# First stage of a hybrid decoder block: order of the DMA queues and of the projection units, and the place of a small matmul

## The diff under test

It does seven things. The DMA of `gbc` is issued right after x block 0, ahead of `ident`; `sgc` and `lamv` go behind the first ten blocks. The GpSimd queue waits for x block 0 before it issues the three weight DMAs. The units of the first head run in the order K0 K1 K2 Q0 Q1 Q2 K3 Q3, then V0 to V3, then K and V of the other blocks in turn. The schedule begins at block 8 and gives up to 8 quanta a block where it gave 6. The two small products behind `lam` move from the end of the stage on VectorE to its 24th step. The matmul of the mixing matrix's row sums and the eight VectorE operations that read it move from the head of the attention to the head of the gate stage, where they take the first two places of the bank table. The first head's PV no longer waits for them. Declarations of semaphores and of `ones` (now kept for the whole kernel) are left out of the diff.

```diff
@@ -117,17 +117,20 @@
 def first_units():
-    return [u for i in range(4) for u in (i, 8 + i, 12 + i)] + [u for i in range(4, 8) for u in (i, 12 + i)]
+    return [0, 1, 2, 8, 9, 10, 3, 11] + [12, 13, 14, 15] + [u for i in range(4, 8) for u in (i, 12 + i)]
 def first_schedule():
-    done, out = 0, []
+    units, done, out = first_units(), 0, []
     for t in range(NB):
         groups = max(0, (t - 2) // 4)
-        ready = 24 * min(groups, 4) + 16 * max(0, groups - 4)
-        done = min(done + 6, ready)
+        ready = 0
+        while ready < NPROJ and (units[ready] % 4 + 4 * (4 <= units[ready] < 8 or units[ready] >= 16)) < groups:
+            ready += 1
+        if t >= 8:
+            done = min(done + 8, 8 * ready)
         out.append(done)
     return out
...
@@ -135,7 +138,8 @@
 def psum_uses():
     order, filled = [0, 1, 2, 3, 7, 4, 5, 6], [0] * 8
-    units = [("vb", hf, s) for hf in range(2) for s in range(NOWN)]
+    units = [("rw", hf) for hf in range(2)]
+    units += [("vb", hf, s) for hf in range(2) for s in range(NOWN)]
     units += [("za",) + x for x in tiles()]
     for n, x in enumerate(tiles()):
         units.append(("u",) + x)
...
@@ -266,6 +270,7 @@
         s_mask_c = semaphore("s_mask_c")
         s_bias = semaphore("s_bias")
         s_lamv = semaphore("s_lamv")
+        s_sgc = semaphore("s_sgc")
         s_gbc = semaphore("s_gbc")
         s_x = [semaphore("s_x%d" % i) for i in range(NX)]
         s_wqkv = [[semaphore("s_w%s%d" % (c, i)) for c in "kqv"] for i in range(2)]
...
@@ -391,11 +394,11 @@
             e = nc.sync
             for t in range(NB):
                 if t == 1:
+                    e.dma_start(out=gbc[:], in_=ng_d[:].partition_broadcast(128)).then_inc(s_gbc, 16)
                     e.dma_start(out=ident[:], in_=ident_d[:, :]).then_inc(s_const, 16)
-                    e.dma_start(out=sgc[:], in_=sgc_d[:, :]).then_inc(s_const, 16)
-                    e.dma_start(out=gbc[:], in_=ng_d[:].partition_broadcast(128)).then_inc(s_gbc, 16)
+                if t == NX:
+                    e.dma_start(out=sgc[:], in_=sgc_d[:, :]).then_inc(s_sgc, 16)
                     e.dma_start(out=lamv[:], in_=lam_d[:].partition_broadcast(128)).then_inc(s_lamv, 16)
-                if t == NX:
                     e.dma_start(out=trim[:], in_=tri_d[:, :]).then_inc(s_mask_c, 16)
                     e.dma_start(out=bias[:], in_=bias_d[:, :]).then_inc(s_bias, 16)
                 if t >= NX:
...
@@ -447,6 +450,8 @@
                                 "(dc p) c -> p dc c", p=128)).then_inc(s_wh[n % NWB], 16)
             v_ones(0)
+
+            e.wait_ge(s_x[0], 16)
             pair_weights(0)
             e.wait_ge(s_hta, NOWN)
...
@@ -560,7 +565,6 @@
                 p, (G, j, which, c0, c1, i_d) = STEPS[n]
                 if n == 0:
                     e.wait_ge(s_vones, 2)
-                    e.wait_ge(s_c3, 1)
                 elif n == FIRST[p]:
                     e.wait_ge(s_vones, 4)
                     e.wait_ge(s_pev, evicted(p, 19))
...
@@ -576,7 +580,7 @@
                 if PVS[n + 1] > PVS[n]:
                     mm.then_inc(s_pv, 1)
-            e.wait_ge(s_const, 32)
+            e.wait_ge(s_const, 16)
             sched = first_schedule()
             for t in range(NB):
                 transposes(t)
...
@@ -584,13 +588,6 @@
                     quantum(0, k)
             for k in range(sched[-1], NQUANTA):
                 quantum(0, k)
-
-            e.wait_ge(s_wsb, 1)
-            e.wait_ge(s_pev, NPROJ // 2)
-            e.wait_ge(s_pea, NPROJ // 2)
-            for hf in range(2):
-                mm = e.matmul(bank(4 + hf), lhsT=ones[:], rhs=wsb[:, 4 * hf:4 * hf + 4, :], start=True, stop=True)
-            mm.then_inc(s_rw, 1)
             qk(0)
             for n in range(NSTEPS):
                 p = STEPS[n][0]
...
@@ -624,6 +621,12 @@
             e.wait_ge(s_exp, NSTEPS)
             e.wait_ge(s_pev, evicted(NH - 1, NPROJ - 1))
+
+            e.wait_ge(s_wsb, 1)
+            for hf in range(2):
+                b = ready(("rw", hf))
+                e.matmul(bank(b), lhsT=ones[:], rhs=wsb[:, 4 * hf:4 * hf + 4, :], start=True, stop=True
+                         ).then_inc(s_full[b], 1)
             for hf in range(2):
                 e.wait_ge(s_wh[hf], 32)
                 for s in range(NOWN):
...
@@ -906,6 +909,13 @@
                     normalize(i - 2)
                 if 0 <= i - 3 < NB and (i - 3) % 2 == 1:
                     evict(i - 3)
+                if i == 24:
+                    e.wait_ge(s_lamv, 16)
+                    e.scalar_tensor_tensor(out=junkp[:, 0:64], in0=lamv[:, 0:64], scalar=1.0, in1=lamv[:, 64:128], op0=ALU.mult,
+                                           op1=ALU.mult, accum_out=lamw[:, 0:1]).then_inc(s_lamp, 1)
+                    e.wait_ge(s_lamp, 1)
+                    e.scalar_tensor_tensor(out=junkp[:, 0:64], in0=lamv[:, 128:192], scalar=1.0, in1=lamv[:, 192:256],
+                                           op0=ALU.mult, op1=ALU.mult, accum_out=lamw[:, 1:2]).then_inc(s_lamp, 1)
                 units = sched[i - 4] // 8 if i >= 4 else 0
                 for k in range(done, units):
...
@@ -918,27 +928,16 @@
             e.wait_ge(s_hta, NOWN)
-            e.wait_ge(s_lamv, 16)
-            e.scalar_tensor_tensor(out=junkp[:, 0:64], in0=lamv[:, 0:64], scalar=1.0, in1=lamv[:, 64:128], op0=ALU.mult,
-                                   op1=ALU.mult, accum_out=lamw[:, 0:1]).then_inc(s_lamp, 1)
-            e.wait_ge(s_lamp, 1)
-            e.scalar_tensor_tensor(out=junkp[:, 0:64], in0=lamv[:, 128:192], scalar=1.0, in1=lamv[:, 192:256],
-                                   op0=ALU.mult, op1=ALU.mult, accum_out=lamw[:, 1:2]).then_inc(s_lamp, 1)
             e.wait_ge(s_lame, 1)
             then_next(e.tensor_tensor(out=lamw[:, 4:5], in0=lamw[:, 3:4], in1=lamw[:, 2:3], op=ALU.subtract))
             then_next(e.tensor_scalar(out=neglam[:], in0=lamw[:, 4:5], scalar1=-LAM_INIT, scalar2=None, op0=ALU.add))
-            e.wait_ge(s_const, 32)
+            e.wait_ge(s_sgc, 16)
             then_next(e.tensor_scalar(out=sgc[:], in0=sgc[:], scalar1=1.0 - LAM_INIT, scalar2=None, op0=ALU.mult))
             e.wait_ge(s_c2, 80)
             e.tensor_tensor(out=wsb[:], in0=wst[:], in1=tri01[:, :].unsqueeze(1).to_broadcast([128, 8, 128]),
                             op=ALU.mult).then_inc(s_wsb, 1)
-            e.wait_ge(s_rw, 1)
-            for g in range(8):
-                ins = e.scalar_tensor_tensor(out=c3[:, g, :], in0=bank(4 + g // 4)[:, g % 4 * 128:(g % 4 + 1) * 128],
-                                             scalar=lnb[:, g:g + 1], in1=c3[:, g, :], op0=ALU.mult, op1=ALU.add)
-            ins.then_inc(s_c3, 1)
             piece = NPIECES
             for n in range(NSTEPS):
                 p = STEPS[n][0]
...
@@ -971,6 +970,14 @@
             s1v = lst[:, 0:32].rearrange("p (s t) -> p s t", t=2)
             s2v = lst[:, 32:64].rearrange("p (s t) -> p s t", t=2)
             mean, var, istd, tmp = lst[:, 64:80], lst[:, 80:96], lst[:, 96:112], lst[:, 112:128]
+
+            for hf in range(2):
+                b, used = USE[("rw", hf)]
+                e.wait_ge(s_full[b], used + 1)
+                for g in range(4 * hf, 4 * hf + 4):
+                    ins = e.scalar_tensor_tensor(out=c3[:, g, :], in0=bank(b)[:, g % 4 * 128:(g % 4 + 1) * 128],
+                                                 scalar=lnb[:, g:g + 1], in1=c3[:, g, :], op0=ALU.mult, op1=ALU.add)
+                ins.then_inc(s_empty[b], 1)
             for hf in range(2):
                 for s in range(NOWN):
                     c1 = 2 * s + hf
```

More of the change, by code:

```diff
@@ L219, in build_nc @@
         epsc = sbuf(es, "epsc", [128, 1], F32)
+        ones = sbuf(es, "ones", [128, 128], BF16)
         with es1:
@@ L243, in build_nc @@
             tri01 = sbuf(es1, "tri01", [128, 128], F32)
-            ones = sbuf(es1, "ones", [128, 128], BF16)
             trim = sbuf(es1, "trim", [128, 128], BF16)
@@ L304, in build_nc @@
         s_wsb = semaphore("s_wsb")
-        s_rw = semaphore("s_rw")
-        s_c3 = semaphore("s_c3")
         s_vbs = semaphore("s_vbs")
```

## What the kernel has to compute

```python
h = rms_norm(x, norm_g)                      # x: (4, 4096, 1024) f32
q, k, v, z_a, u, v_b, z_b, g_a, g_b = split(h @ w_in)      # 9 sections of 1024
lam = exp(sum(lam_q1*lam_k1)) - exp(sum(lam_q2*lam_k2)) + lam_init
o = diff_attention(q, k, v, lam, alibi_slopes)             # 8 heads, 2 maps each, causal
y_a = rms_norm(o, subln_g) * (1 - lam_init) * silu(z_a)
# branch B, chunks of 128 positions, 8 groups of 128 channels:
vn = layer_norm(gelu(v_b), ln_g, ln_b)
mixed = tril(w_s) @ vn + b_s          # the ln_b part is (row sums of tril(w_s)) * ln_b
y_b = gelu(u) * mixed * silu(z_b)
merged = sigmoid(g_a) * (y_a @ w_a) + sigmoid(g_b) * (y_b @ w_b)
out = rms_norm(x + merged @ w_out, final_g)
```

## Where the time went without the edit

| | |
|---|---|
| median of three runs | 1342.26 us (1339.61 to 1343.51) |
| the profiled execution: its time, its span | 1340.3 us, 1339.1 us |
| PE / ACT / DVE busy, share of the span | 92% / 53% / 42% |
| spans of the cores | 1332.6 to 1339.1 us |

### Its profile

One profiled execution on the slowest core, in us unless ns is written; L12 is line 12 of the kernel. 1 busy time (PEld: TensorE's weight loads), 2 busy tenths in 40 slices (PEclk: granted clock), 3 DMA queues, 4 the chain that ended last, 5 costly groups with the idle time before them and its releaser, 6 DMA issues.

```text
span 1339.1 us, 27350 instructions; the slowest of 8 cores (1332.6 to 1339.1 us)
## 1 busy us (share of the span) xinstructions
PE 1233.5 (92%) x9886; PEld 682.9 (51%) x9886; DVE 565.4 (42%) x1041; ACT 712.5 (53%) x1131; POOL 132.3 (10%) x184
## 2 busy tenths in 40 slices
PE   1687999999999999999898979999999999999997
PEld 1454566566566456456464644444555444444443
DVE  3583223323422422533435467840347521233367
ACT  4585777777777777667565564433333211111143
POOL 1001001002001101101011151000000001101000
PEclk9798999999999999999999967999999999999999
DMA  9854000002100000400000072224235204175024
GB/s 214 248 150 49 1 2 2 1 2 27 23 1 2 1 1 2 49 1 2 1 2 1 2 92 36 32 32 57 38 81 110 48 1 63 50 140 63 1 80 173
DMA packets 64193, 63.05 MB, mean 47 GB/s; under 512 B 2880, under 2 KB 53440, under 8 KB 64064
## 3 DMA queue, kind: packets, MB, share of 16 engines
q0 software_dynamic: 49920, 25.17, 15.6%
q1 hardware_dynamic: 14144, 36.12, 8.5%
HBM read 78.06 MB, written 8.39 MB: 65 GB/s over the span
## 4 chain that ended last, share of the span: by engine, by line
PE 81%; ACT 6%; issue 4%; DVE 4%; DMA 4%; POOL 1%; ACTq 0%; DVEq 0%; POOLq 0%
PE psall L621 29%; PE psall L555 13%; PE psall L516 12%; PE psall L522 9%; PE psall L539 9%; ACT sb_P L753 5%; PE psall L632 4%; PE psall L683 4%; DMA sb_wV<-w_in 4%; POOL sb_P L472 1%; DVE sb_KT L858 1%; PE psall L648 1%; PE psall L658 1%; PE psall L488 0%; ACT sb_junk L695 0%
## 5 line engine op out<-in xcount | busy, mean ns | idle before, releaser
L753 ACT ACTIVATE sb_P<-psall,sb_bias 128x256 bf16<-128x256 f32 (+3 forms) x696 | 498.9, 749 | 209.8 <-PE psall L539 206.1
L555 PE MATMUL psall<-sb_V,sb_P 128*128 128x130 bf16 x3192 | 278.8, 223 | 40.5 <-ACT sb_P L753 21.9
L621 PE MATMUL psall<-sb_hT_own,sb_wh 128*128 128x512 bf16 x1280 | 294.5, 379 | 0.0
L555 PEld LDWEIGHTS psall<-sb_V,sb_P 128*128 128x128 bf16 x3192 | 207.9, 98 | 125.2 <-issue 84.0
L621 PEld LDWEIGHTS psall<-sb_hT_own,sb_wh 128*128 128x128 bf16 x1280 | 123.3, 98 | 139.9
L539 PE MATMUL psall<-sb_QT,sb_KT 64*128 64x512 bf16 (+3 forms) x1060 | 181.9, 341 | 0.0
L780 ACT ACTIVATE sb_tA<-psall 128x512 bf16<-128x512 f32 x96 | 57.3, 597 | 219.4 <-PE psall L621 219.3
L472 POOL TENSOR_TENSOR sb_P<-sb_P,sb_trim 128x256 bf16<-128x256 bf16 x128 | 89.0, 696 | 608.5 <-ACT sb_P L753 608.4
L861 DVE CAST sb_V<-psall 128x512 bf16<-128x512 f32 x58 | 40.1, 692 | 161.9 <-PE psall L522 161.9
L539 PEld LDWEIGHTS psall<-sb_QT,sb_KT 64*128 64x128 bf16 x1060 | 50.8, 93 | 88.7 <-issue 47.5
L858 DVE CAST sb_KT<-psall 128x512 bf16<-128x512 f32 x62 | 42.8, 690 | 110.0 <-PE psall L516 110.0
(11 more groups left out here) (119 smaller groups left out, 1009.1 us busy)
## 6 DMA issues: line engine op xcount, KB each, us to landing
sb_xt<-x SPq DMA_DIRECT2D x32, 512.0 KB, 15.8
sb_wh<-w_in POOLq DMA_DIRECT2D x24, 512.0 KB, 11.5
sb_o_n<-x SPq DMA_DIRECT2D x8, 512.0 KB, 10.3
sb_YA<-x SPq DMA_DIRECT2D x8, 512.0 KB, 11.0
out<-sb_o_n SPq DMA_DIRECT2D x16, 256.0 KB, 2.1
out<-sb_YA SPq DMA_DIRECT2D x16, 256.0 KB, 2.2
sb_wK<-w_in POOLq DMA_DIRECT2D x4, 512.0 KB, 11.1
sb_wQ<-w_in POOLq DMA_DIRECT2D x4, 512.0 KB, 13.2
```

The lines of the kernel that those rows point to most:

```text
L555: mm = e.matmul(reg, lhsT=P[n % NP][:, m, i * 128:(i + 1) * 128], rhs=V[p % 2][:, NOWN * which + j, :], start=first, stop=False, skip_grou ...
L621: mm = e.matmul(bank(b), lhsT=wt[:, dc, c4 * 128:(c4 + 1) * 128], rhs=srcT[:, dc, tg * 512:(tg + 1) * 512], start=(dc == 0), stop=(dc == 7))
L753: ex = e.activation(out=P[n % NP][:, :, a:b], in_=S[:, :, a:b], func=AF.Exp, scale=0.125, bias=bias[:, col:col + 1])
```

## A guess before measuring

It took the first stage as serial, bound by DMA bytes for 17 blocks, then by the engines at 2.05 to 2.4 us a block. Terms 14 + 5 - 2 = 17 us won gave 1325 us, range 1318 to 1334 us.

## On the chip

Change in run time: -1.0%.

The changed kernel takes 1328.8 us against 1341.8 us of the kernel before beside it: ratio 0.990, 95% interval 0.9885 to 0.9914, so 13 us less. In a few runs, one of the changed kernel's four (1491.68 us) and two of the five of the last experiment among them, the cores of one die ran at a lower clock and the time was far longer; the ratios leave these runs out. The prediction was 1325 us with a range of 1318 to 1334 us.

A forecast was written before the change was run, and what follows sets the result against it.

The forecast's parts named there:

- the forecast's first point: First stage: V goes behind all K and Q of the own blocks, so TensorE's 11.6 us wait for V weights should vanish.
- Block 1 comes some 8 us earlier: Start of the first stage: the change lets block 1, which reached ScalarE only at 17.5 us, come some 8 us earlier.
- The first 17 blocks last to about 50 us: First stage: bytes stay and DMA engines are full, so the first 17 blocks last to about 50 us, an estimate.
- the byte estimate: First stage: the first 17 blocks' end, about 50 us, estimated from their share of the full DMA engines' rate.
- the 50 and 85 us forecast: First stage: the first 17 blocks last to about 50 us, and block 31 is transposed at some 85 us.
- the sum: First stage, last 14 blocks: 2.05 us each, or up to 2.4 with 8 quanta and a transposition: 29 to 34 us.
- The 14 us of the first stage: First stage: block 31 transposed at some 85 us in place of 99.3, about 14 us won.
- The end of the stage: Before the first PV: without waiting for the row sums it could start at about 109 us, not 114.0: 5 us won.
- The gate stage: Gate stage, from 817 us: row sums cost TensorE about 1 us, their missed bank about another: 2 us lost.
- The rival in which V lands after TensorE wants it: First stage: later weights land after 55 us, TensorE stands as long as before; about 1347 us; chance of slower 0.02.

The follow-up runs named there:

- the last experiment: The changed kernel with only lamv moved behind block 31 and the two lambda products at the end of VectorE's stage: 1324.06 us, ratio 0.9881.

## Afterwards

### Why the prediction was right, and where it was off

The changed kernel took 1328.8 us and the kernel before 1341.8 us; 1325 us was predicted, within 1318 to 1334 us.

- **The main cause of the 13 us is that V's units stand behind all K and Q of the own blocks, with the schedule that goes with it.** This was the forecast's first point, and it held. With the order of units and the schedule alone, the kernel took 1333.1 us (ratio to before 0.9942, 7.8 us), TensorE's wait for the V weights (7.0 to 11.7 us over the cores) was gone, and block 31's transposes came 6.2 us earlier. The rest of the 13 us is the row sums, below. The order and the pace of 8 quanta were not told apart. With everything changed but these two, the kernel took 1341.5 us (ratio 0.9991): the new queue order issues the Q weights at 7.4 us in place of 2.6 (slowest cores), TensorE then stood 8.4 to 11.7 us for the Q weights and 8.8 to 10.4 us for those of V, and that ate what the row sums won.
- **"Block 1 comes some 8 us earlier" was right and worth nothing in this kernel.** It came at 9.15 us in place of 17.5 on the slowest cores (its landing 5.8 us earlier by the mean of the cores). With the old queues put back the time was 1327.9 us and block 31 came at 90.0 us in place of 89.0 (means of eight cores). The stretch without work had only moved, from before block 1 to before block 10. Whether the early start is worth something once nothing holds block 10 back was not run.
- **"The first 17 blocks last to about 50 us" is the step that failed.** The forecast let the bytes set the pace for 17 blocks, the x stream being even, and the engines only behind them. But block 16, the 17th, was transposed only from 56.05 us on, on the slowest core. ScalarE had stood 10.16 us for block 10, until 37.87 us, and from block 9's transposes at 41.10 us the seven blocks up to it took 2.14 us each, which is the engines' own pace: they set it from there on, and a stall ahead of them isn't made good by blocks that land faster afterwards. Block 16 had landed at 50.3 us, as the byte estimate said, but that is luck: in the kernel with the small transfers last it landed at 41.0 us on the slowest core. These four small transfers, which stand ahead of block 10, are the cause of the stall. With them moved behind x, the longest wait for any block was 3.5 us over the cores, block 16's transposes began at 51.4 us and block 31's at 83.6 us on the slowest core, and the time was 1319.3 us. That is near the 50 and 85 us forecast, but the engines' pace made it so and not the bytes.
- **From block 16 on the sum was right.** It said 2.05 to 2.4 us a block; from 56.05 to 90.62 us, 15 blocks took 2.30 us each.
- **The 14 us of the first stage were 8.7 us on the slowest cores (99.3 to 90.6 us) and 7.0 us by the mean of eight (96.1 to 89.0 us).** The 5 us and more that are missing are the stall just named. (50 us and 29 to 34 us make 79 to 84 us; the forecast called that some 85.) The time was off by 4 us only, as the terms behind it came out better than forecast: 5.4 us won in place of 5 up to the first PV, 0.8 us lost in place of 2 from there to the end (slowest cores).
- **The end of the stage was sized well:** 5 us were forecast for the row sums, and the way from block 31's transposes to the first PV, the first product of the attention's weights with V, went from 14.8 to 9.3 us, 5.5 us. With the row sums alone put back the kernel took 1331.8 us, 3.4 us above the changed one by the ratios, 5.9 us by the mean spans.
- **The gate stage cost 0.5 to 1 us, not 2.** By the mean of the cores the kernel takes 0.5 us longer from the start of that stage to its end. On the slowest core the two matmuls take 0.8 us of TensorE until the next starts. Two of the eight PSUM banks hold the row sums until VectorE has read them, and the first was missed for about 0.3 us: the seventh activation waited 1.34 us in place of the 1.04 us of its neighbours; that this is the bank is read from the table of banks, and was not tested. The lines of the changed kernel's slowest core:

```profile
804.17 1.01 PE L628 MATMUL psall<-sb_wsb,sb_ones 128*128 128x512 bf16 x2
804.98 15.38 PE L635 MATMUL psall<-sb_wh,sb_hT_own 128*128 128x512 bf16 x65
...
815.38 2.04 DVE L978 SCALAR_TENSOR_TENSOR sb_c<-psall,sb_lnb,sb_c 128x128 f32<-128x128 f32 x8
...
816.48 0.60 ACT L766 ACTIVATE sb_Z<-psall 128x512 bf16<-128x512 f32 x1 [1.04 <-PE psall L635]
...
818.51 0.60 ACT L766 ACTIVATE sb_Z<-psall 128x512 bf16<-128x512 f32 x1 [1.34 <-PE psall L635]
```

- The rival in which V lands after TensorE wants it did not come about: its first unit began at 65.38 us on the slowest core, and the V weights had landed at 58.7 us. In the kernel with the small transfers last, where V's first unit comes at 57.7 to 60.6 us, three cores do wait for them, 0.3 to 0.7 us: the next limit is near.

### What to carry to other kernels

When a stage waits for its loads, ask which unit of work can go ahead with what has already landed, and order the work by that: it was worth 7.8 us here, and bringing block 1 forward by itself nothing. Read the bytes moved beside the busy share of the DMA engines: at a share of 1.07 they moved 222 GB/s in one window and 298 in the one before it. Small transfers between large ones cost more than their bytes: they belong behind the stream when nothing needs them yet (352 KB, here 9 us of 1329). And compare the mean of the cores beside the slowest one: in one and the same run the parts of one transfer landed within 2.4 us on one core and within 9.8 us on another.

### What was not expected of the hardware

- Two queues that both had work shared the engines by packets, one for one (571 to 570, then 749 to 748, in 8 us each), though their packets differ in size: 2.09 MB of x went with 0.29 MB of weights, and with small packets in x's queue 1.23 MB with 0.38 MB.
- `lamv`, 128 KB in which 128 partitions read the same 1 KB, took very different times. On the changed kernel's slowest core its first 90 packets of 1 KB took 97 ns each on the mean, but the 34 that began between 26 and 30 us took 365 ns, where 4 KB packets of x took 185 ns at the same time. Over the eight cores of that run its 128 packets took 62 to 248 ns on the mean. That the common source is the reason was not tried.
- On some cores a lag of one of the 16 parts stays: on the slowest, block 10's last part came 9.8 us behind its first, and nine blocks later it was still 10.4 us; on five of the eight, block 10's parts lay within 5 us.
